# Retention state updates of the sample group: from eight 64-row products in one place to two groups of four 32-row products around and inside gate tiles

## The chip, the cores and the metric

The kernel runs on one core of a Trainium2 chip, as one launch. The metric is the device time of an execution in microseconds (us). Three executions of the kernel before took 1141.17, 1144.89 and 1317.33 us; the median is 1144.89. Engines: TensorE (PE, its weight loads as PEld), VectorE (DVE), ScalarE (ACT), GpSimd (POOL) and SyncE (SP). SP issues the loads from HBM and POOL most stores; each of these queues works in order.

## The reference, cut to what matters

One step of a two-layer trunk: layer 0 is sparse softmax attention, layer 1 is retention, and each is followed by a mixture of experts. There are 256 prompt tokens and a sample group of eight sequences with eight tokens each, width 1024. The change lies in layer 1. Retention has four heads, with keys and queries of 256 and values of 512, and each sequence of the sample group has a state of 256 x 512 per head:

```
q, k, v, g = split(x @ w_in)                     # then rope on q and k
inner = (q k^T) * decay mask
o = inner v + (q state) * cross_decay
new_state = chunk_decay * state + (k * k_decay)^T v
out = (silu(g) * normalised(o) * gain) @ w_out
```

For the sample group new_state is a product over eight tokens, per sequence and head, added to the decayed old state. All eight new states are outputs. The prompt makes a state of its own, from zero.

## The kernel before, in words

The projection w_in of layer 1 comes in twelve units of 512 columns (2 MB each, called ("rin", 0) to ("rin", 11)); 0 to 3 are queries and keys, 4 to 7 the values, 8 to 11 the gate g. A unit is worked on in three token tiles: t = 0 and 1 are the prompt's, t = 2 the sample group's 64 tokens. Each fp32 operand is split in a rounded part and a remainder, so a prompt tile is 24 passes and the sample tile 16 (`project`, line 1160). `high_part` (line 687, ScalarE) rounds a unit into another slot of the ring, and `low_part` (line 698, VectorE) then writes the remainder over the unit in place. Units 8 to 11 all round into the same slot, so `high_part` waits for the last product of the unit before (`HIGH_BEFORE`).

The stretch around the change begins after unit 7 and ends with the output projection's first product. TensorE works there in this order (lines 1541 to 1555): head 0; then for n = 0, 1, 2 the gate tile (n, 0), a set of state updates, the gate tiles (n, 1) and (n, 2), another set, head n + 1, and in the last two rounds one more set; then the three tiles of gate unit 11 with transposes of the gated output among them. In the program gate tile (n, t) is tile t of unit 8 + n; where this text names a tile with a unit's number, as (11, 2), it is tile 2 of unit 11.

A *head* (`head`, line 1502) makes the inner products of a prompt head ("inner"), its final state ("rstate", two banks) and its outputs ("ro", two banks). VectorE masks the inner products and takes the moments of the outputs (line 2512); ahead of the moments it does the remainder of the next gate unit (line 2518). ScalarE rounds that unit (line 1851), copies the prompt state out of its banks, and normalises the outputs with the moments, which frees their banks (line 1860).

A *set* (`state`, line 1475) is one sequence. It has sixteen state passes, (q state) for two 128-row halves of the key dimension and four heads, each writing its 32 rows of one bank (line 1489). Then it has eight update products, (k * k_decay)^T v, of 64 rows by 512 columns, each into a bank of its own (line 1499); two take different halves of the rows. VectorE adds each to the decayed state in the ring, which empties the bank (line 2497), and masks the keys for the next set (line 2490). The updates use four banks in turn, so the fifth product of a set waits until VectorE has emptied the first one's.

States go through two slots of the ring, in turn: SP loads state s once state s - 2 has been stored (line 807), and POOL stores each half of a state after its fourth eviction (line 878).

All eight banks are numbered by hand in `psum_uses` (line 157); `fill` (line 1113) makes a product wait until the use of its bank before has been emptied. The order of work on each engine is the order of the program.

## Time and profile before

| | us |
|---|---|
| median of three executions | 1144.89 |
| lowest and highest | 1141.17, 1317.33 |
| span of the profiled execution, first to last instruction | 1140.0 |
| TensorE busy in it | 1090.0 (96%) |
| VectorE busy | 569.8 (50%) |
| ScalarE busy | 329.8 (29%) |
| mean DMA rate | 280 GB/s |

The profile is of one execution, whose span is known and stands for its own time. Busy time on TensorE is modelled from pipelined matmuls, so a product that waits for a bank between its passes can count as busy. Line numbers are those of the kernel before.

### The profile page before, as it was taken

The numbers are of one execution on the slowest core, as the hardware profiler recorded it, in microseconds if no ns is written. First come the engines' busy times: TensorE is split into PE (matmuls) and PEld (weight loads), VectorE is DVE, ScalarE is ACT, GpSimd is POOL, SyncE is SP. The second block draws the span as 40 slices with busy tenths as digits, with TensorE's granted clock in tenths as the row PEclk, the third lists the DMA queues.
The fourth block names the chain that finished last, engine by engine and source line by source line (L and its number), as shares of the span: only waits on it lengthen the run. The fifth ranks groups of instructions, "written<-read, shape, count | busy, mean of one in ns | idle before, by whom it ended". The sixth has DMA issues, their size and how long they took to land.

```text
span 1140.0 us, 14419 instructions
## 1 busy us (share of the span) xinstructions
PE 1090.0 (96%) x5534; PEld 637.2 (56%) x5534; DVE 569.8 (50%) x1083; ACT 329.8 (29%) x535; POOL 42.6 (4%) x77
## 2 busy tenths in 40 slices
PE   7999999999999999999999999999999999999992
PEld 5877656645443434335888855555787443434330
DVE  5677586646223323228675255648747323333225
ACT  5335256514111111114434324316523211111111
POOL 1300000000000000000000000111000000000000
PEclk9999999999999999999999999999999999999996
DMA  9434371956599999993324459997548699999961
GB/s 322 138 117 151 127 289 73 369 223 270 212 428 381 432 429 427 429 409 122 122 102 146 148 221 332 322 349 262 203 192 320 261 430 406 430 427 430 427 293 47
DMA packets 62890, 319.72 MB, mean 280 GB/s; under 512 B 5026, under 2 KB 5058, under 8 KB 50418
## 3 DMA queue, kind: packets, MB, share of 16 engines
q1 hardware_dynamic: 54386, 288.93, 63.9%
q0 software_dynamic: 8160, 28.80, 6.8%
q10 hardware_dynamic: 288, 1.23, 0.3%
q8 instruction: 38, 0.62, 0.2%
q14 instruction: 18, 0.15, 0.0%
HBM read 296.05 MB, written 22.89 MB: 280 GB/s over the span
## 4 chain that ended last, share of the span: by engine, by line
PE 86%; DVE 6%; DMA 5%; issue 1%; ACT 1%; SPq 0%; POOL 0%; DVEq 0%; ACTq 0%; POOLq 0%
PE bank L1178 30%; PE bank L1006 18%; PE bank L1035 9%; PE bank L966 4%; DMA ring<-in_w_exp_up 3%; PE bank L1499 3%; PE bank L1245 2%; PE bank L978 2%; PE bank L979 1%; PE bank L944 1%; PE bank L1489 1%; PE bank L1516 1%; PE bank L1314 1%; PE bank L1413 1%; PE bank L1399 1%
## 5 line engine op out<-in xcount | busy, mean ns | idle before, releaser
L1178 PE MATMUL bank<-ring_parts,XTt_parts 128*128 128x512 f32 x576 | 181.3, 396 | 0.3 <-DVE ring L2497 0.3
L1178 PE MATMUL bank<-ring_parts 128*128 128x512 f32 x576 | 180.7, 392 | 0.0
L1006 PE MATMUL bank<-ring,XTt 128*64 128x512 f32 x768 | 168.6, 593 | 2.3 <-DMA ring<-in_w_exp_up 2.3
L1178 PEld LDWEIGHTS bank<-ring_parts,XTt_parts 128*128 128x128 f32 x576 | 106.2, 188 | 30.1 <-issue 8.3
L1178 PEld LDWEIGHTS bank<-ring_parts 128*128 128x128 f32 x576 | 107.4, 188 | 24.1 <-issue 1.8
L1006 PEld LDWEIGHTS bank<-ring,XTt 128*64 128x64 f32 x768 | 55.4, 137 | 109.0 <-issue 107.3
L1035 PE MATMUL bank<-ring,arena 128*64 128x512 f32 x512 | 114.8, 601 | 0.6 <-DMA ring<-in_w_exp_down 0.6
L2047 DVE TENSOR_TENSOR arena<-XTt,bank 128x512 f32<-128x512 f32 x16 | 17.3, 1080 | 194.4 <-PE bank L1006 194.4
L707 DVE TENSOR_TENSOR ring_parts<-ring,ring_parts 128x4096 fp32r<-128x4096 f32 x21 | 92.7, 4420 | 22.8 <-ACT ring_parts L696 22.8
L696 ACT ACTIVATE ring_parts<-ring 128x4096 fp32r<-128x4096 f32 (+1 forms) x29 | 84.3, 2913 | 12.6 <-DMA ring<-in_w_in_ret 6.7
L1668 ACT ACTIVATE arena<-bank 128x512 f32<-128x512 f32 (+6 forms) x116 | 53.5, 489 | 89.1 <-PE bank L1178 49.8
L1035 PEld LDWEIGHTS bank<-ring,arena 128*64 128x64 f32 x512 | 36.7, 138 | 70.7 <-issue 64.9
L2035 DVE TENSOR_TENSOR Xt<-Xt,bank 128x512 f32<-128x512 f32 (+1 forms) x96 | 59.8, 678 | 20.4 <-PE bank L979 19.7
L2065 DVE SCALAR_TENSOR_TENSOR arena_parts<-bank,arena,arena_parts 128x512 fp32r<-128x512 f32 x32 | 24.0, 751 | 88.5 <-ACT arena_parts L1637 88.5
L1178 PE MATMUL bank<-ring_parts,arena_parts 128*128 128x512 f32 x256 | 60.8, 396 | 0.6 <-DVE arena_parts L2565 0.6
L1006 PE MATMUL bank<-arena,XTt 128*64 128x512 f32 x256 | 56.3, 592 | 0.0
L1637 ACT ACTIVATE arena_parts<-bank,arena 128x512 fp32r<-128x512 f32 x32 | 22.0, 688 | 116.8 <-PE bank L1035 116.8
L1178 PEld LDWEIGHTS bank<-ring_parts,arena_parts 128*128 128x128 f32 x256 | 47.7, 188 | 12.1 <-issue 0.8
L1694 ACT ACTIVATE arena<-bank 128x512 f32<-128x512 f32 (+1 forms) x32 | 18.3, 574 | 97.2 <-PE bank L1178 86.0
L2497 DVE SCALAR_TENSOR_TENSOR ring<-ring,bank 128x512 f32<-128x512 f32 x64 | 39.0, 681 | 13.0 <-PE bank L1499 13.0
L966 PEld LDWEIGHTS bank<-arena_parts 128*128 128x128 f32 x320 | 38.9, 188 | 9.1 <-issue 8.9
L966 PE MATMUL bank<-arena_parts 128*128 128x256 f32 x320 | 41.7, 287 | 0.0
(263 smaller groups left out, 1288.9 us busy)
## 6 DMA issues: line engine op xcount, KB each, us to landing
ring<-in_w_exp_down SPq DMA_DIRECT2D x32, 2048.0 KB, 13.8
ring<-in_w_exp_up SPq DMA_DIRECT2D x32, 2048.0 KB, 14.8
ring<-in_w_exp_gate SPq DMA_DIRECT2D x16, 2048.0 KB, 14.4
arena<-in_w_exp_gate SPq DMA_DIRECT2D x16, 2048.0 KB, 19.5
ring<-in_w_in_ret SPq DMA_DIRECT2D x12, 2048.0 KB, 9.4
ring<-in_state_ret SPq DMA_DIRECT2D x16, 1024.0 KB, 6.7
out_state_s<-ring POOLq DMA_DIRECT2D x16, 1024.0 KB, 6.1
ring<-in_w_in_attn SPq DMA_DIRECT2D x5, 2048.0 KB, 8.2
```

Of the source, the lines that this page charges most:

```text
L696: act.activation(rounded(key)[:, k], weights(key)[:, k], ACT.Copy).then_inc(second_high if d == 2 else high_ready, 1)
L707: dve.tensor_tensor(single(weights(key)), weights(key), rounded(key), ALU.subtract).then_inc(low_ready, 1)
L966: last = pe.matmul(bank[b][:, c * 256:(c + 1) * 256], single(x[:, t, d]), to, start=(t == i == 0), stop=(t == 2))
L978: pe.matmul(bank[b][0:r, :], to, single(ys[:, half]), start=True, stop=False)
L1006: last = pe.matmul(ps[64 * j:64 * j + 64, :], xs[:, k, x0:x0 + 64], w[:, k, :], start=(k == 0), stop=(k == KC - 1))
L1035: last = pe.matmul(ps[64 * j:64 * j + 64, :], hT[:, k, 64 * j:64 * j + 64], expert_slot(4 + j)[:, k, h * 512:(h + 1) * 512], start=(k == 0 ...
L1178: last = pe.matmul(ps[:, 0:width], x(t, a, k), w[c][:, k, 0:width], **at)
L1499: pe.matmul(ps[:, :], kd[own, h, c * 128:(c + 1) * 128], v[own, 2, h, :], start=True, stop=True).then_inc(full(("update", s, j)), 1)
L1668: return act.activation(out, in_, ACT.Copy)
L2035: dve.tensor_tensor(y, y, ps[0:r, :], ALU.add).then_inc(free, 1)
L2065: dve.scalar_tensor_tensor(out=single(yslow[:, half]), in0=ps[:, :], scalar=gs, in1=single(ys[:, half]), op0=ALU.mult, op1=ALU.subtract).t ...
L2497: dve.scalar_tensor_tensor(out=st[:, 2 * h + c, :], in0=st[:, 2 * h + c, :], scalar=GAMMA8[h], in1=ps[:, :], op0=ALU.mult, op1=ALU.add).th ...
```

## The change

The eight update products of a set become two groups of four, one for each 128-row half of the key dimension. The four products of a group are the four heads: each has 32 rows (four sequences by eight tokens) in a row group of its own and writes a bank of its own, 2 to 5. For this ScalarE spreads keys and values of the sample group to the four row groups ahead of time (`KK`, `VV`), instead of copying them to the other half of the rows, and VectorE masks the keys two sets ahead in two buffers (`KD`).

A set's first half (its eight state passes, then its group of products) now stands directly ahead of a gate tile, behind the wait for that unit's remainder where the tile is the unit's first, and its second half in the middle of that tile. Set 0 is laid around head 0's products. The sets stand at the tiles that `STATE_AT` names, so none is left beside heads 1 to 3. The loads of states 3 and 5 move ahead of those of gate units 10 and 11, and state 0's store ahead of head 0's prompt state. A state's halves are now halves of the key dimension (`state_rows`), each with its own semaphore. VectorE's remainder of the next gate unit stays behind the inner products and ahead of the moments. The banks are numbered anew; the third tile of a gate unit, of unit 11 too, uses bank 0 in place of bank 2.

```diff
-          + [("rin", u) for u in range(8)] + [("state", 0), ("rin", 8), ("state", 1), ("rin", 9), ("state", 2)]
-          + [("rin", 10), ("state", 3), ("state", 4), ("rin", 11), ("state", 5), ("state", 6), ("state", 7), ("rout", 0)]
+          + [("rin", u) for u in range(8)] + [("state", 0), ("rin", 8), ("state", 1), ("rin", 9), ("state", 2), ("state", 3)]
+          + [("rin", 10), ("state", 4), ("state", 5), ("rin", 11), ("state", 6), ("state", 7), ("rout", 0)]
...
-STATES = [(0, 1), (2, 3, 4), (5, 6, 7)]
+STATE_AT = {(0, 0): 1, (0, 2): 2, (1, 0): 3, (1, 1): 4, (2, 0): 5, (2, 1): 6, (2, 2): 7}
...
-    def state(s, last=False):
-        for j in range(8):
-            take(("update", s, j), ((5, 0, 1, 2) if last else (3, 4, 5, 2))[j % 4])
-
-    def head(h):
-        take(("inner", h), 0)
-        take(("rstate", h, 0), 1)
-        take(("rstate", h, 1), 2)
-        take(("ro", h, 0), 3)
-        take(("ro", h, 1), 4)
+    def update(s, c):
+        for h in range(RH):
+            take(("update", s, 4 * c + h), 2 + h)
 
     take(("sinner",), 1)
     take(("so", 0), 6)
     take(("so", 1), 7)
-    head(0)
+    update(0, 0)
+    take(("inner", 0), 1)
+    take(("rstate", 0, 0), 0)
+    update(0, 1)
+    take(("rstate", 0, 1), 1)
+    take(("ro", 0, 0), 0)
+    take(("ro", 0, 1), 2)
     for n in range(4):
-        take(("rin", 8 + n, 0), 0)
+        for t in range(3):
+            s = STATE_AT.get((n, t))
+            if s is not None:
+                update(s, 0)
+            take(("rin", 8 + n, t), (0, 1, 0)[t])
+            if s is not None:
+                update(s, 1)
         if n < 3:
-            state(STATES[n][0])
-        take(("rin", 8 + n, 1), 1)
-        take(("rin", 8 + n, 2), 2)
-        if n < 3:
-            state(STATES[n][1])
-            head(n + 1)
-            for i in STATES[n][2:]:
-                state(i, True)
+            take(("inner", n + 1), 1)
+            for c in range(2):
+                take(("rstate", n + 1, c), 2 + c)
+            for t in range(2):
+                take(("ro", n + 1, t), 4 + t)
...
-    k8 = np.exp((DSEQ - 1 - i % DSEQ)[:, None, None] * lg[None, None, :]) * ks
-    c["ksel"] = np.where((i[:, None] % SAMPLE // DSEQ == np.arange(NSEQ)[None, :])[:, :, None], k8, 0).reshape(128, -1)
+    k8 = np.exp((DSEQ - 1 - i % DSEQ) * lg[i // 32]) * ks
+    c["kmask"] = np.where(i[:, None] % 32 // DSEQ == np.arange(4)[None, :], k8[:, None], 0)
...
-        kd = part(D).rearrange("p (h d) -> p h d", h=RH)
+        KD = part(512).rearrange("p (b d) -> p b d", b=2)
+        KK = part(512).rearrange("p (g d) -> p g d", g=2)
+        VV = slot(3)[:, LOW_X:SLOT].rearrange("p (g n) -> p g n", g=2)
...
-            return states[s, 2 * half:2 * half + 2].rearrange("h (c p) n -> p (h c) n", p=128)
+            return states[s, :, 128 * half:128 * half + 128, :].rearrange("h p n -> p h n")
...
+                                     state_rows(A["state_ret"][0], u, half)).then_inc(state_in[u % 2][half], 16)
...
+            store_state(0)
             store_prompt_state(0)
             for n in range(3):
-                store_state(STATES[n][0])
-                store_state(STATES[n][1])
+                for t in range(3):
+                    if (n, t) in STATE_AT:
+                        store_state(STATE_AT[n, t])
...
-            def state(s):
+            def state(s, c):
                 g = s // 4
-                if s == 0:
+                if s == c == 0:
                     wait_emptied(pe, "sinner")
                     pe.wait_ge(qm_ready, 1)
                     for h in range(RH):
                         values_there(h, 2)
-                if s % 4 == 0:
+                if s % 4 == c == 0:
                     for h in range(RH):
                         pe.matmul(so[g][32 * h:32 * h + 32, :], innS[0:64, h, 32 * g:32 * g + 32], v[0:64, 2, h, :], start=True, stop=False)
-                wait_landed(pe, ("state", s))
+                pe.wait_ge(state_in[s % 2][c], 16 * (s // 2 + 1))
                 st = weights(("state", s))
-                for c in range(2):
-                    for h in range(RH):
-                        last = pe.matmul(so[g][32 * h:32 * h + 32, :], QM[:, 2 * h + c, s, :], st[:, 2 * h + c, :],
-                                         start=False, stop=(s % 4 == 3 and c == 1))
-                if s % 4 == 3:
+                for h in range(RH):
+                    last = pe.matmul(so[g][32 * h:32 * h + 32, :], QM[:, 2 * h + c, s, :], st[:, 4 * c + h, :],
+                                     start=False, stop=(s % 4 == 3 and c == 1))
+                if s % 4 == 3 and c == 1:
                     last.then_inc(full(("so", g)), 1)
-                if s == 0:
-                    pe.wait_ge(twice_ready, 3)
-                pe.wait_ge(kd_ready, s + 2)
-                for j in range(8):
-                    h, c, own = update_of(j)
-                    ps = fill(("update", s, j))
-                    pe.matmul(ps[:, :], kd[own, h, c * 128:(c + 1) * 128], v[own, 2, h, :],
-                              start=True, stop=True).then_inc(full(("update", s, j)), 1)
-
-            def head(h):
+                if s == c == 0:
+                    pe.wait_ge(spread_ready, 1 + RH)
+                if c == 0:
+                    pe.wait_ge(kd_ready, s + 2)
+                banks = [fill(("update", s, 4 * c + h)) for h in range(RH)]
+                for h in range(RH):
+                    own = slice(32 * h, 32 * h + 32)
+                    pe.matmul(banks[h][:, :], KD[own, s % 2, c * 128:(c + 1) * 128], VV[own, g, :],
+                              start=True, stop=True).then_inc(full(("update", s, 4 * c + h)), 1)
+
+            def inner(h):
...
+            def prompt_state(h, c):
+                ps = fill(("rstate", h, c))
+                for t in range(2):
+                    last = pe.matmul(ps[:, :], kt[:, t, h, c * 128:(c + 1) * 128], v[:, t, h, :], start=(t == 0), stop=(t == 1))
+                last.then_inc(full(("rstate", h, c)), 1)
+
+            def outputs(h):
...
+                s = STATE_AT.get((n, t))
+                if s is not None:
+                    state(s, 0)
+                project(fill(("rin", 8 + n, t)), t, x_parts, parts(("rin", 8 + n)),
+                        lines=None if s is None else lambda i: state(s, 1) if i == 2 else None).then_inc(full(("rin", 8 + n, t)), 1)
...
-            head(0)
+            state(0, 0)
+            inner(0)
+            prompt_state(0, 0)
+            state(0, 1)
+            prompt_state(0, 1)
+            outputs(0)
             for n in range(3):
-                gate(n, 0)
-                state(STATES[n][0])
-                gate(n, 1)
-                gate(n, 2)
-                state(STATES[n][1])
-                head(n + 1)
-                for s in STATES[n][2:]:
-                    state(s)
+                for t in range(3):
+                    gate(n, t)
+                inner(n + 1)
+                for c in range(2):
+                    prompt_state(n + 1, c)
+                outputs(n + 1)
...
+            def spread_keys():
+                act.wait_ge(rk_ready, 12)
+                for g in range(2):
+                    for h in range(RH):
+                        last = copy(KK[32 * h:32 * h + 32, g, :], kt[32 * g:32 * g + 32, 2, h, :])
+                last.then_inc(spread_ready, 1)
...
+            def spread_values(h):
+                wait_emptied(act, "rin", 4 + h, 2)
+                for g in range(2):
+                    last = copy(VV[32 * h:32 * h + 32, g, :], v[32 * g:32 * g + 32, 2, h, :])
+                last.then_inc(spread_ready, 1)
...
+                    spread_keys()
+                elif n > 4:
+                    spread_values(n - 5)
+            spread_values(3)
...
             def keys_of(s):
-                if s == 0:
-                    dve.wait_ge(twice_ready, 1)
+                if s < 2:
+                    dve.wait_ge(spread_ready, 1)
                 else:
-                    wait_full(dve, "update", s - 1, 7)
-                dve.tensor_tensor(kd, kt[:, 2], ksel[:, s, :].unsqueeze(2).to_broadcast([128, RH, RQ]), ALU.mult).then_inc(kd_ready, 1)
-
-            def state(s):
+                    wait_full(dve, "update", s - 2, 7)
+                dve.tensor_scalar(KD[:, s % 2, :], KK[:, s // 4, :], kmask[:, s % 4:s % 4 + 1], None, ALU.mult).then_inc(kd_ready, 1)
+
+            def state(s, c):
                 st = weights(("state", s))
-                for j in range(8):
-                    h, c, _ = update_of(j)
+                for h in range(RH):
+                    j = 4 * c + h
                     ps = wait_full(dve, "update", s, j)
-                    dve.scalar_tensor_tensor(out=st[:, 2 * h + c, :], in0=st[:, 2 * h + c, :], scalar=GAMMA8[h], in1=ps[:, :],
+                    dve.scalar_tensor_tensor(out=st[:, j, :], in0=st[:, j, :], scalar=GAMMA8[h], in1=ps[:, :],
                                              op0=ALU.mult, op1=ALU.add).then_inc(freed(("update", s, j)), 1)
-                if s < NSEQ - 1:
-                    keys_of(s + 1)
+                if c and s < NSEQ - 2:
+                    keys_of(s + 2)
...
             keys_of(0)
-            head(0)
+            keys_of(1)
+            state(0, 0)
+            inner(0)
+            state(0, 1)
+            outputs(0)
             for n in range(3):
-                gate(n, 0)
-                state(STATES[n][0])
-                gate(n, 1)
+                for t in range(3):
+                    s = STATE_AT.get((n, t))
+                    if s is not None:
+                        for c in range(2):
+                            state(s, c)
+                    if t < 2:
+                        gate(n, t)
                 half(n)
-                state(STATES[n][1])
-                head(n + 1)
-                for s in STATES[n][2:]:
-                    state(s)
+                inner(n + 1)
+                low_part(dve, NIN + 8 + n + 1)
+                outputs(n + 1)
```

## Rows read from the trace of the kernel before

**Rows 1.** The page: the chain that ended last, share of the span by engine.

```profile
PE 86%; DVE 6%; DMA 5%; issue 1%; ACT 1%; SPq 0%; POOL 0%; DVEq 0%; ACTq 0%; POOLq 0%
```

**Rows 2.** Four stretches: length, busy per engine (instructions), TensorE clock, DMA share, GB/s.

```profile
657.20:688.50 31.30, 31.15 (x143) 19.25 (x142) 13.78 (x23) 6.64 (x10) 2.63 (x4) 1.00 0.69 251
688.50:724.00 35.50, 35.50 (x151) 20.21 (x150) 20.96 (x30) 11.54 (x12) 4.14 (x6) 1.00 0.86 308
724.00:767.40 43.40, 43.23 (x191) 22.65 (x190) 26.96 (x39) 11.43 (x12) 5.65 (x8) 1.00 0.98 352
767.40:804.90 37.50, 37.34 (x168) 22.15 (x168) 30.56 (x44) 23.80 (x26) 4.15 (x6) 1.00 0.72 269
```

**Rows 3.** TensorE in order of time, 688 to 708: start, us, line, operation, count.

```profile
688.51 1.92 PE L1489 MATMUL bank<-ring,arena 128*32 128x512 f32 x16
690.37 4.82 PE L1499 MATMUL bank<-arena 64*128 64x512 f32 x16
695.11 1.13 PE L1505 MATMUL bank<-arena 128*128 128x256 f32 x4
...
702.45 0.74 PE L1178 MATMUL bank<-ring_parts,XTt_parts 128*128 128x512 f32 x2
...
708.11 1.92 PE L1489 MATMUL bank<-ring,arena 128*32 128x512 f32 x16
```

**Rows 4.** TensorE, set 0: its score products, and its update passes in windows of growing length.

```profile
671.62 1.06 PE L1484 MATMUL bank<-arena 64*32 64x512 f32 x8
...
674.47 1.13 PE L1499 MATMUL bank<-arena 64*128 64x512 f32 x4
...
674.47 1.99 PE L1499 MATMUL bank<-arena 64*128 64x512 f32 x8
```

**Rows 5.** The chain of waits from 655 on, in order of time: start, us, what.

```profile
665.39 0.86 PE bank L1523 x2
...
679.29 9.29 PE bank L1178 x40
...
742.13 3.69 DVE ring L2497 x6
```

**Rows 6.** ScalarE in order of time; in brackets the idle time before and what ended it.

```profile
650.73 3.63 ACT L696 ACTIVATE ring_parts<-ring 128x4096 fp32r<-128x4096 f32 x1 [6.67 <-DMA ring<-in_w_in_ret]
...
668.04 1.45 ACT L1860 ACTIVATE arena<-bank,arena 128x512 f32<-128x512 f32 x2 [0.43 <-DVE arena L2509]
...
690.62 3.62 ACT L696 ACTIVATE ring_parts<-ring 128x4096 fp32r<-128x4096 f32 x1
...
704.94 1.45 ACT L1860 ACTIVATE arena<-bank,arena 128x512 f32<-128x512 f32 x2 [0.44 <-DVE arena L2509]
...
791.29 0.30 ACT L1846 ACTIVATE arena<-arena,epst 128x2 f32<-128x2 f32 x1 [2.43 <-DVE arena L2504]
...
799.62 0.60 ACT L1880 ACTIVATE arena<-bank 128x512 f32<-128x512 f32 x1
```

**Rows 7.** VectorE in order of time: the sample group's scores, and a gate unit's remainder.

```profile
659.44 0.42 DVE L2481 TENSOR_TENSOR arena<-bank,arena 64x256 f32<-64x256 f32 x1
...
697.98 4.41 DVE L707 TENSOR_TENSOR ring_parts<-ring,ring_parts 128x4096 fp32r<-128x4096 f32 x1
```

**Rows 8.** Lines 810 (state loads) and 881 (state stores), 1 MB each: issue to landing.

```profile
DMA to landing us min/median/max: 5.2/6.7/8.3
...
DMA to landing us min/median/max: 4.6/6.1/7.4
```

**Rows 9.** VectorE: product with gate tile (11, 0), and the halves of tile (11, 2).

```profile
800.26 0.69 DVE L2535 TENSOR_TENSOR arena<-arena 128x512 f32<-128x512 f32 x1 [2.74 <-ACT arena L1880]
...
807.53 0.69 DVE L2540 TENSOR_TENSOR arena<-arena,bank 64x512 f32<-64x512 f32 x1
```

**Rows 10.** Two stretches around the start of the first experts, columns as in rows 2.

```profile
308.00:311.50 3.50, 1.59 (x10) 0.62 (x6) 1.03 (x1) 0.60 (x1) 0.00 (x0) 1.00 1.01 431
311.50:314.90 3.40, 3.40 (x11) 1.18 (x11) 0.93 (x4) 0.53 (x2) 0.00 (x0) 0.50 1.04 443
```

36 lines of the change are left out of this document (9 added, 27 removed).

## The prediction

> **What bounds the kernel now.** I read the page's chain of waits first: seven eighths of the span lie on TensorE [rows 1]. The change touches one stage, so I cut that stage at three points that recur, the last product of the gate tiles of projection units 8, 9 and 10 (call them G0, G1, G2), and end it at the first product of the output projection, R. Before, the four intervals take 31.3, 35.5, 43.4 and 37.5 us, 147.7 in all [rows 2]; TensorE is booked busy throughout, the clock is full, and the DMA engines are at 98% in the third interval, at 352 GB/s. "Busy" hides waits inside an instruction, so I looked next at how one set of state updates runs. From its first state product to the next other work a set takes 695.11 - 688.51 = 6.60 us: 1.86 for the sixteen state passes, 4.74 for the sixteen update passes [rows 3]. The first pairs are fast: four passes (two products, each in its own half of the rows) end 1.13 us after they start, eight after 1.99 [rows 4]. All sixteen need 4.82 [rows 3]. The rest is the pace of the evictions: the chain hands over from the update products to VectorE, which evicts six in 3.69 us, 0.61 each [rows 5]. So a set is slow on TensorE because VectorE empties its banks, and TensorE stands in line.
>
> The second thing to see is what follows each G. The gate units 8 to 11 share one slot for the rounded weights, so ScalarE can round the next unit only after G: it starts at 690.62, 2.1 us after G0, behind two small steps for the sample half of the gate, and takes 3.62 [rows 6]. VectorE then forms the remainder in 4.41 [rows 7]. Back to back that is G + 2.1 + 3.6 + 4.4 = G + 10.2 us (with handovers) before the next gate tile may start. Before, TensorE has a whole set (6.6) and a head (inner products, prompt state, outputs: 695.11 to 702.45, 7.34 [rows 3]) to do in that time, 13.9 us. VectorE, busy with evictions, starts the remainder only at 697.98, it ends at 702.39, and TensorE goes on at 702.45. That cover is exact now. In the chain after it, VectorE's moments and ScalarE's normalisation free the two output banks 4.0 us after the remainder ends (706.39, the end of the second row of [rows 6] at 704.94); today a gate tile runs meanwhile.
>
> **What the change does to a set.** Each set becomes two half sets. The eight state passes of one cost 1.0 us (a group of eight with the same 32 columns ends after 1.06 [rows 4]). The four update products have 32 rows each, and occupy all four row groups, in two rounds. The trace has no 32-row product. The bounds: as fast as a pair, 0.97 us to the next start (1.13 less the overlap that [rows 4] shows between 1.13 and 1.99), or one after another, four times the 0.86 that a product with 128 rows takes in the chain [rows 5], 3.44. I take 1.05, the pair and a change of shape, because the pair shows that row groups run beside each other. The Trainium skill, "TensorE: Matmul & The Clock Gate", section "Measured speedup vs the span model", gives four row tiles 3.07 times the rate of one after another; by it a group of four would be an estimated 1.12 us, and the sixteen groups 1.1 us dearer. No run here shows it; the pairs in the trace agree in kind.
>
> A half set is then 2.05, I use 2.0; a second break in a gate tile costs 0.2 for the change between shapes. Eight sets fall from 8 x 6.60 = 52.8 to 16 x 2.0 + 8 x 0.2 = 33.6 us: **19.2 us less on TensorE**. The evictions themselves (64 x 0.6) stay, under half a gate tile each: four end some 3.5 us after the products' start (1.1 + 2.4), and TensorE reaches the next group after 1.05 + 2.83 + 1.0 = 4.9 in a long tile, 3.9 in a short one. Where that cover is gone the difference is waited.
>
> **What is late next.** Times below are set from TensorE's stretches (first gate tile of a unit 5.66, from 702.45 to 708.11; the other two 9.29 [rows 3, 5]).
>
> Interval 1. Set 0 comes first, and its first products need the masked scores, which VectorE finishes at 659.86, behind its weight remainder [rows 7]; TensorE is there some 1.1 us after the stretch's start at 657.2 and waits 1.7. Then 1.0 + 3 sets (12.0) + a head (7.34). Set 1's first group needs bank 2, now held by head 0's second output until ScalarE has normalised it, 3.2 us after that product ends (665.39 + 0.86 to 668.04 + 1.45 [rows 5, 6]); a state half covers 1.0, so 2.4 are waited. With the tiles (14.95 + 0.4) and the scores (1.07) the interval is 40.9, not 31.3, because two more sets moved into it.
>
> Intervals 2 and 3. Between G and the next unit only the head is left, 7.4 us against 10.2: a wait of 2.8. The wait for the remainder stands ahead of the half set too, so nothing fills it. Then sets 3 and 5 need banks 4 and 5, which hold the head's outputs until 4.0 us after the remainder; less 1.0 for the state half, 3.0 more. Interval 2: 10.2 + 4.05 + 1.05 + 5.86 + 2.0 + 1.0 (scores of the second group) + 4.0 + 9.49 = 37.65. Interval 3: the same without that 1.0, with a third set (4.0) and a break (0.2), 40.85, and a wait for set 7. Its slot is set 5's: eviction, 0.3 to issue, 6.1 for the store, 6.7 for the load (medians, [rows 8]) bring the second half at about the time it is wanted, with the longest of both 2.8 late; I take 1.0. So 41.85.
>
> Interval 4. No set is left to cover the head's end, and a chain on ScalarE and VectorE sets R: remainder at G2 + 10.2, outputs normalised + 4.0, rounding of the output weights + 3.6, then sample deviation to silu of gate tile (11, 0), 791.29 to 800.22, + 8.93 [rows 6]. The last unit's tiles now use banks 0, 1, 0, so tile (11, 2) waits for that silu, where before it had bank 2. R needs bank 0 again, freed when VectorE has added the halves: 800.26 to 807.53 + 0.69, 7.96 later [rows 9]. That is 34.75 with handovers, against 37.5.
>
> The four give 40.9 + 37.65 + 41.85 + 34.75 = 155.15, **7.5 us more than before**: 19.2 saved, about 27 of new waits. TensorE takes its work in order, so behind each of these waits the gate tile queues, behind that ScalarE's silu, VectorE's product with it, and the next G.
>
> **Edits at nothing.** ScalarE's sixteen spreading copies (some 0.6 us each, for three larger ones) lie in its idle time, such as the 6.67 ahead of 650.73 [rows 6]; without that cover they would delay a rounding by some 6 us. Keys masked two ahead take VectorE less than the 1.2 us per set of before. SP now asks for state 3 ahead of unit 10, whose slot comes free only at G0, and for state 5 ahead of unit 11, whose slot comes free at G1; both states' slots are let go earlier, so nothing is held up. On POOL state 0's store passes head 0's prompt state, whose buffer is wanted again only a head later. A semaphore for each half lets a half set start when its own half has landed. After R everything is as before and moves with R.
>
> **The clock.** It fell to 1.2 GHz (0.50) once where TensorE had been busy only 1.59 of 3.5 us [rows 10]. Around units 9 and 10 TensorE would wait twice for 3 us with 1 us between, and in interval 4 for some 4 twice. One such stretch of 3.4 us costs at most 1.7. None to five: 0 to 8.5; I take 4.
>
> **Sum.** 1140.0 (the profiled span) + 7.5 + 4 = 1151.5. The shown runs lie 1.1 (lowest) and 4.9 (median) above that span, so about 1154.
>
> **Rivals.**
> *The waits don't come (faster).* Place: between G and the next unit. If the remainder and the output banks are ready when the head ends, intervals 2 and 3 lose 5.8 each and the clock stays: 1136 to 1138; if the tail chain hides too, the full 19.2: 1122 to 1126. It decides at 7.4 us from G to remainder; the rows give 10.2 from three steps that each start on the one before. For it: VectorE has fewer evictions there. 15%.
> *The four products don't run together.* Each group 3.44 for 1.05, 16 x 2.4 = 38 more, all on the path: about 1190. Against it: the pairs. 4%.
> *DMA becomes the bound.* At 352 GB/s and 98% [rows 2], states 4 and 7 come later than the medians say, each by up to a transfer (6.7), or the clock falls at every wait: 1163 to 1172. 14%.
> *Nothing changes:* evictions still pace TensorE, and the waits equal the gain: 1142 to 1147, part of the forecast's lower end.
>
> **Chances.** Forecast (1142 to 1163) 67%, the rivals as above. The range 1139 to 1167 leaves out the fuller forms of each rival, some 2 in 10. Against a bound of 2% (1122 and 1168, what a measurement of this kernel can tell from no change): faster 3%, within 87%, slower 10%.
>
> **What would show it.** Update groups that last about 1 us, with no eviction ahead of the fifth product. TensorE idle ahead of the first product of units 9, 10, 11, released by the weight remainder; ahead of the update groups of sets 1, 3, 5, released by ScalarE's normalisation; ahead of tile (11, 2) and of R. I am wrong if G to the next unit is well under 10 us, if a group takes over 1.3, or if the largest wait is for state loads.

## The result, and the profile after

The changed kernel is slower by 1.6%: a median of 1163.52 us, ratio of runs to the kernel before 1.0158, 95% interval [1.0129, 1.0186]. Of its four executions one was disturbed (2749 us): the median counts it, the ratio leaves it out, and the median of the other three is 1161.86 us. Run again beside other kernels it took 1162.15 us, 1.0149 [1.0127, 1.0172]. The forecast was 1154 us, range 1139 to 1167. The profiled execution has a span of 1163.5 us, against 1140.0 before. These 23.5 us are more than the times differ by (1.58% is 18), because the span before is close to that kernel's lowest time (1141.17 us) and the span after belongs to the longest of the three (1165.18). A second trace of the changed kernel spans 1161.0, with the same stage (165.8 us).

The stage starts at 658.74 (1.5 us later than before); G0, G1, G2 and R lie at 705.41, 745.29, 789.16 and 824.10. The four intervals and the rest of the span in the trace after, columns as in [rows 2] (length; busy of TensorE, its weight loads, VectorE, ScalarE, GpSimd; clock; DMA share; GB/s):

```profile
658.74:705.41 46.67, 42.48 (x208) 21.69 (x208) 22.18 (x41) 8.52 (x13) 4.90 (x7) 0.89 0.87 297
705.41:745.29 39.88, 33.94 (x159) 18.45 (x158) 20.45 (x33) 11.31 (x12) 4.87 (x7) 0.91 0.82 291
745.29:789.16 43.87, 38.15 (x184) 19.51 (x182) 23.66 (x37) 11.19 (x12) 4.88 (x7) 0.92 0.78 282
789.16:824.10 34.94, 27.25 (x103) 19.38 (x102) 23.77 (x33) 24.14 (x28) 1.85 (x3) 0.88 0.60 207
824.10:1163.50 339.40, 311.23 (x1482) 162.99 (x1482) 131.38 (x238) 63.38 (x92) 3.74 (x7) 0.95 0.76 317
```

The chain that ended last, which was 86% TensorE's in [rows 1], from the page after:

```profile
PE 81%; DVE 7%; DMA 5%; ACT 3%; issue 3%; SPq 0%; POOL 0%; DVEq 0%; ACTq 0%; POOLq 0%
```

Together the four intervals ("the stage") are 165.4 us against 147.7 in [rows 2], and what follows R is 339.4 against 335.1 (1140.0 - 804.9). Three columns stand out. TensorE's busy time in the four falls from 147.2 to 141.8 although the stage takes longer, so TensorE stands idle now, about 23.5 us. And the granted clock, 1.00 throughout before, is 0.88 to 0.92. DMA, 98% in the third interval of before, is at 78%.

Where TensorE stands idle is told by its waits in the trace after, between 655 and 860 us (line, what it waited for, us in total, times, longest):

```profile
PE bank L1501 <- ACT arena L1879: 6.0, 2, 3.0
PE bank L1490 <- DVE ring_parts L709: 5.6, 2, 2.9
PE bank L1180 <- DVE arena L2560: 4.1, 1, 4.1
PE bank L1180 <- DVE ring_parts L709: 2.8, 1, 2.8
PE bank L1501 <- issue: 2.3, 1, 2.3
PE bank L1486 <- DVE arena L2165: 1.9, 1, 1.9
PE bank L1180 <- ACT arena L1899: 0.7, 1, 0.7
...
```

L1486 are the sample group's score products, L1490 the state passes, L1501 the groups of four, L1180 the gate and output tiles, L709 the weight remainder, L1879 the normalisation, L1899 silu, L2560 VectorE's sum of the halves of tile (n, 2). Two names need care. The group that waits for "issue" is set 1's: it starts at 681.21, when the normalisation that holds bank 2 has ended (681.11). The score products start at 661.74, when VectorE has masked the scores (661.54); L2165 is the work just ahead of that. No row has an eviction (L2516) as what was waited for ahead of an update group: the evictions are hidden. TensorE in order of time around G0 (start, us, line; in brackets idle time and what ended it):

```profile
697.26 1.07 PE L1490 MATMUL bank<-ring,arena 128*32 128x512 f32 x8
698.26 1.14 PE L1501 MATMUL bank<-ring,arena 32*128 32x512 f32 x8
699.33 2.12 PE L1180 MATMUL bank<-ring_parts 128*128 128x512 f32 x8
...
705.41 1.03 PE L1507 MATMUL bank<-arena 128*128 128x256 f32 x4
...
711.87 1.02 PE L1528 MATMUL bank<-arena 128*128 128x512 f32 x2
715.82 1.06 PE L1490 MATMUL bank<-ring,arena 128*32 128x512 f32 x8 [2.93 <-DVE ring_parts L709]
719.90 2.09 PE L1501 MATMUL bank<-ring,arena 32*128 32x512 f32 x8 [3.01 <-ACT arena L1879]
```

A state half takes 1.00 us (697.26 to 698.26) and a group 1.07 (to 699.33), where the whole set took 6.60 in [rows 3]. After G0 the head ends 7.5 us later, and the next unit starts at G0 + 10.41. VectorE's remainder that it waits for, in order of time:

```profile
711.34 4.43 DVE L709 TENSOR_TENSOR ring_parts<-ring,ring_parts 128x4096 fp32r<-128x4096 f32 x1 [3.68 <-ACT ring_parts L698]
```

It starts 5.9 us after G0, with VectorE idle for 3.68 us ahead of it until ScalarE has rounded the unit; in [rows 7] it started 9.5 us after G0 (688.5), because evictions stood before it. So from G to the next unit it is 3.5 us less (10.41 for 13.95), with no idle time left between rounding, remainder and unit, and TensorE's cover has become 6.5 us shorter (7.5 for 13.9): the difference is the wait.

The last row of TensorE above lasts 2.09 us where the same eight passes lasted 1.14 at 698.26. The clock had fallen. Stretches of the trace after (length, TensorE busy, clock, DMA share, GB/s):

```profile
706.00:716.80 10.80, 7.87 (x29) 1.00 0.93 328
716.80:723.60 6.80, 3.79 (x16) 0.50 0.87 339
723.60:757.80 34.20, 30.24 (x147) 1.00 0.85 295
757.80:764.60 6.80, 5.04 (x15) 0.50 0.36 139
```

After the waits for the remainders of units 9 and 10 TensorE runs at the lower level, 1.2 GHz, during the wait that comes next and for the start of the gate tile behind it; at unit 11 the stretch begins in the wait itself. From 658.7 to 829.5 the trace has 37.5 us at 0.50, in six stretches, each of which begins in or just behind a wait; before, it had none there.

### The profile page after: what moved, and what is told of

It is laid out like the page before. It is cut to its first block, busy times and chain, and to the rows that moved or that the text cites. A ratio compares the mean times of both kernels' runs of the same rounds, so it can differ in the third digit from the quotient of the medians.

```text
span 1163.5 us, 14457 instructions
## 1 busy us (share of the span) xinstructions
PE 1090.0 (94%) x5534; PEld 635.2 (55%) x5534; DVE 564.0 (48%) x1083; ACT 334.8 (29%) x548; POOL 42.5 (4%) x77
## 4 chain that ended last, share of the span: by engine, by line
PE 81%; DVE 7%; DMA 5%; ACT 3%; issue 3%; SPq 0%; POOL 0%; DVEq 0%; ACTq 0%; POOLq 0%
PE bank L1180 29%; PE bank L1008 18%; PE bank L1037 9%; PE bank L968 3%; DMA ring<-in_w_exp_up 3%; PE bank L1247 2%; PE bank L980 2%; PE bank L1501 2%; ACT ring_parts L698 2%; PE bank L946 1%; PE bank L981 1%; PE bank L1490 1%; PE bank L1316 1%; PE bank L1415 1%; PE bank L1401 1%
## 5 line engine op out<-in xcount | busy, mean ns | idle before, releaser
L1180 PE MATMUL bank<-ring_parts,XTt_parts 128*128 128x512 f32 x576 | 187.7, 407 | 2.8 <-DVE ring_parts L709 2.8
L1180 PE MATMUL bank<-ring_parts 128*128 128x512 f32 x576 | 184.6, 397 | 0.7 <-ACT arena L1899 0.7
L1180 PEld LDWEIGHTS bank<-ring_parts,XTt_parts 128*128 128x128 f32 x576 | 109.7, 195 | 38.9 <-issue 12.9
L1180 PEld LDWEIGHTS bank<-ring_parts 128*128 128x128 f32 x576 | 108.7, 191 | 28.7 <-issue 4.9
L2066 DVE TENSOR_TENSOR arena<-XTt,bank 128x512 f32<-128x512 f32 x16 | 17.3, 1079 | 195.0 <-PE bank L1008 195.0
L709 DVE TENSOR_TENSOR ring_parts<-ring,ring_parts 128x4096 fp32r<-128x4096 f32 x21 | 92.8, 4421 | 37.5 <-ACT ring_parts L698 37.5
L1180 PE MATMUL bank<-ring_parts,arena_parts 128*128 128x512 f32 x256 | 63.4, 409 | 4.8 <-DVE arena L2560 4.1
L2516 DVE SCALAR_TENSOR_TENSOR ring<-ring,bank 128x512 f32<-128x512 f32 x64 | 39.7, 682 | 42.1 <-PE bank L1501 42.1
L1180 PEld LDWEIGHTS bank<-ring_parts,arena_parts 128*128 128x128 f32 x256 | 49.8, 196 | 17.0 <-issue 5.4
## 6 DMA issues: line engine op xcount, KB each, us to landing
ring<-in_w_exp_down SPq DMA_DIRECT2D x32, 2048.0 KB, 13.8
```

Of the source, the lines that this page charges most:

```text
L709: dve.tensor_tensor(single(weights(key)), weights(key), rounded(key), ALU.subtract).then_inc(low_ready, 1)
L1180: last = pe.matmul(ps[:, 0:width], x(t, a, k), w[c][:, k, 0:width], **at)
L2516: dve.scalar_tensor_tensor(out=st[:, j, :], in0=st[:, j, :], scalar=GAMMA8[h], in1=ps[:, :], op0=ALU.mult, op1=ALU.add).then_inc(freed(("u ...
```

## The experiments

Two theories stood at the beginning. **A:** the waits are as long as forecast, and what the forecast missed is the clock that falls behind them. **B:** the waits are worth what they are, and something else (the groups themselves, or ScalarE's and VectorE's chain) sets the time.

**Waits filled.** `warm` multiplies the identity by constants (128 x 512, a result that nobody reads), into a bank that the next use overwrites:

```diff
+                    warm(fill(("rstate", 0, 0)), 2)
                     wait_emptied(pe, "sinner")
...
                     pe.wait_ge(kd_ready, s + 2)
+                    if s == 1:
+                        warm(fill(("rin", 8, 1)), 2)
+                    elif s in (3, 5):
+                        warm(fill(("rin", 9 if s == 3 else 10, 0)), 3)
...
                 if t == 0:
+                    if n:
+                        warm(fill(("rin", 8 + n, 0)), 3)
                     pe.wait_ge(low_ready, NIN - 1 + 8 + n)
...
+                        if u == kh == i == 0:
+                            warm(fill(("proj", 1, 0, 1)), 4)
```

> The changed kernel, with products of no use (128 x 512, about 0.86 us each) put ahead of the new waits: two ahead of set 0, two ahead of set 1's first group, three ahead of the waits for the remainders of units 9, 10 and 11, three ahead of the groups of sets 3 and 5 that wait for the output banks, four ahead of the output projection. They lie inside the waits, so they cost little themselves (at most 0.3 us a place). Theory: the waits let the clock fall, and the fall is what the forecast under-sized; TensorE stays at 1.00 in the stage, where the changed kernel shows 37.5 us at 0.50. The waits themselves stay as long as they are. Intervals 1 to 4 then come near the forecast without its clock term (40.9, 37.7, 41.9, 34.8 against 46.7, 39.9, 43.9, 34.9), and the time falls by 9 to 12 us, to 1151 to 1155. Rival: the groups of 32 rows or the smaller share of work lower the clock, whatever stands in the waits; the stretches at 0.50 stay and the time with them, 1161 to 1166.

Measured: 1157.84 us, 1.0125 [1.0102, 1.0147]. The intervals of its trace:

```profile
656.82:698.65 41.83, 41.45 (x215) 20.92 (x215) 21.79 (x41) 8.51 (x13) 4.90 (x7) 1.00 0.92 332
698.65:736.78 38.13, 37.54 (x171) 19.82 (x170) 20.46 (x33) 11.31 (x12) 4.87 (x7) 1.00 0.86 302
736.78:780.28 43.50, 41.23 (x195) 20.45 (x194) 23.67 (x37) 11.19 (x12) 4.88 (x7) 1.00 0.84 298
780.28:816.78 36.50, 32.84 (x117) 22.03 (x116) 24.47 (x34) 25.50 (x29) 1.85 (x3) 0.91 0.50 170
```

Three intervals stay at 1.00 and are 4.8, 1.8 and 0.4 us shorter than after, with 32-row groups in all of them: the rival falls. In the times the gain is 4.3 us against the changed kernel's second set of runs, and the two intervals overlap; the stage of the traces is the clearer sign (160.0 us for 165.4 and 165.8). The gain is less than the 9 to 12 expected, because the third interval now waits for state 7's load, and the fourth, where nothing was put ahead of tile (11, 2), waits there with a stretch at 0.50 behind it. From the waits of this trace, tile (11, 2) and state 7:

```profile
PE bank L1180 <- ACT arena L1908: 2.6, 1, 2.6
PE bank L1491 <- DMA ring<-in_state_ret: 1.9, 1, 1.9
```

**Tile (11, 2) in a bank of its own.**

```diff
-            take(("rin", 8 + n, t), (0, 1, 0)[t])
+            take(("rin", 8 + n, t), (0, 1, 2 if n == 3 else 0)[t])
```

> The changed kernel, with the last sample tile of the gate, (11, 2), in bank 2 in place of bank 0. Theory: the output projection's first product waits 4.1 us, and tile (11, 2) 0.7, because they share bank 0 with tile (11, 0) in turn; in bank 2 the tile does not wait for tile (11, 0)'s silu, its own silu and the product with it come earlier, and the output projection waits about 0 to 1; with the wait goes the stretch at 0.50 that follows it (822.6 to 829.5). Together 4 to 6.5 us less than the changed kernel: 1157 to 1160. Rival: the chain of remainder, normalisation, rounding of the output weights, silu and the last products of VectorE sets the output projection, not the bank; the wait only changes its name, and the time stays within 1.5 us of the changed kernel's.

Measured: 1157.80 us, 1.0118 [1.0096, 1.0140], 4.4 less than the changed kernel in its second comparison (by the ratios 3.5, their intervals overlap). The trace decides for the theory in the stage: R waits 0.4 us, tile (11, 2) not at all, no stretch at 0.50 follows, and the fourth interval is 28.9 us for 34.9 and 35.2:

```profile
789.29:818.21 28.92, 25.71 (x103) 18.49 (x102) 18.03 (x25) 22.25 (x24) 1.85 (x3) 0.94 0.62 218
```

**Both together**, so that the forecast can be read without its clock term:

> The changed kernel with both earlier edits: products of no use in the waits, and tile (11, 2) in bank 2. With the waits filled alone, tile (11, 2) waited 2.57 us for bank 0, the transposes ahead of it 0.82, and the clock then stood at 0.50 for 6.83 us. Theory: with the bank of its own the tile waits no longer, no stretch at 0.50 is left in the stage, and the four intervals come to 154 to 157 us against 160.0 with filled waits alone, about what the forecast said without its clock term (155.2); the time falls to 1152 to 1155. Rival: ScalarE and VectorE set the end of the stage whatever the bank; the wait moves to the output projection and the time stays at 1156 to 1159.

Measured: 1154.68 us, 1.0083 [1.0053, 1.0112].

```profile
660.02:701.84 41.82, 41.44 (x216) 20.93 (x216) 21.98 (x41) 8.52 (x13) 4.91 (x7) 1.00 0.94 332
701.84:739.99 38.15, 37.56 (x171) 19.82 (x170) 20.44 (x33) 11.31 (x12) 4.88 (x7) 1.00 0.88 312
739.99:782.53 42.54, 41.22 (x195) 20.45 (x194) 23.66 (x37) 11.19 (x12) 4.89 (x7) 1.00 0.80 292
782.53:814.26 31.73, 29.98 (x117) 19.85 (x116) 20.79 (x29) 23.89 (x27) 1.85 (x3) 1.00 0.61 210
```

The whole stage runs at 1.00 and takes 154.2 us; time and stage lie where the theory had them. The first three intervals are 0.9, 0.5 and 0.7 us longer than forecast (40.9, 37.65, 41.85). The fourth can't be set against the forecast: its tile (11, 2) has another bank, and the four products of no use ahead of R now fill hardly any wait, so they cost some 3 us themselves (an estimate: 31.7 us for the 28.9 above):

```profile
811.16 3.67 PE L1128 MATMUL bank<-com 128*128 128x512 f32 x8 [0.68 <-ACT arena L1908]
```

Of the two theories A is borne out: with the waits filled the clock stays up, and three intervals come within 0.9 us of the forecast without its clock term.

**One wait and its fall**, taken away with useful work: head 0 begins with what has nothing to wait for.

```diff
-            state(0, 0)
             inner(0)
             prompt_state(0, 0)
+            state(0, 0)
+            prompt_state(0, 1)
             state(0, 1)
-            prompt_state(0, 1)
             outputs(0)
```

VectorE's order and two of head 0's banks follow.

> The changed kernel, with head 0 begun by its inner products and the first half of its prompt state and set 0's halves behind them; every other wait stays. It prices one wait and the fall of the clock behind it. Theory: the wait of 1.86 us goes, and head 0 with set 0 takes 12.8 us as with filled waits, not 16.1; 1.9 + 3.2, so 4 to 5.5 us less than the changed kernel: 1156 to 1159. Rival: the clock falls at the next wait all the same and stays down longer there (set 1's group, 2.3 us), so only the wait itself is saved: 1160 to 1162.

Measured: 1161.83 us, 1.0156 [1.0129, 1.0182]: nothing gained, against the theory, though the stage in the trace was 4.1 us shorter. So the changed kernel was timed again, then this one.

> The changed kernel once more, beside the others, because the kernel that only loses the wait at the start measured the same although its stage is 4.1 us shorter in the trace (161.3 us against 165.4): its profiled run reached the stage 2.0 us later. Theory: the stage's trace is right and the rest is scatter ahead of the stage; the median of more runs of the changed kernel then lies at 1163 to 1167, its ratio to before at 1.016 to 1.020. Rival: the saving at the start is given back after the stage in every run; the median lies at 1160 to 1162.5.

Measured: 1162.15 us; by its own number the rival's. Its trace has a stage of 165.8 us again, from 656.59 to 822.39.

> The changed kernel without the wait at the start, once more. Its stage is 4.1 to 4.5 us shorter in its trace than in two traces of the changed kernel (161.3 us against 165.4 and 165.8), its times are the same (1161.8 against 1162.2), and in its profiled run TensorE reached the stage at 660.8 us, where the two others reach it at 658.7 and 656.6. Theory: what lies ahead of the stage scatters by some 4 us from run to run, through short stretches at 0.50 there, and this hid the gain; with more runs the time falls to 1157.5 to 1160.5 and a second trace shows a stage of 161 to 162 us. Rival: the start of the stage comes later whenever head 0 is begun so, and nothing is gained: the trace shows a start at 660 or later again, and the time stays at 1161 to 1163.

Measured: 1158.00 us, 1.0118 [1.0091, 1.0145]. The stage begins at 657.61 this time; its first interval:

```profile
657.61:700.06 42.45, 39.37 (x208) 20.59 (x208) 21.84 (x41) 8.52 (x13) 4.90 (x7) 0.96 0.94 326
```

4.2 us less than after, and the time falls by as much (1162.2 to 1158.0). Of the two sets of runs the second agrees with the trace; why the first came out 3.8 us longer is not settled beyond this, that TensorE reached the stage 3.2 us later in its profiled run, with more time at 0.50 ahead of it. The eleven executions of both sets have a median of 1160.2, against 1162.0 for the changed kernel's eight, so in the time a gain of the whole 4 us is not shown. In the stage a wait of 1.9 us cost some 4.2: 1.1 is idle time (set 1's group waits 0.75 longer now), and 3.1 is busy time of the same 208 passes (42.48 to 39.37), the clock.

**The groups at the old places**: the first half of the change alone, every set where it had been.

```diff
-STATE_AT = {(0, 0): 1, (0, 2): 2, (1, 0): 3, (1, 1): 4, (2, 0): 5, (2, 1): 6, (2, 2): 7}
+STATES = [(0, 1), (2, 3, 4), (5, 6, 7)]
...
+            def both(s):
+                for c in range(2):
+                    state(s, c)
...
+                gate(n, 0)
+                both(STATES[n][0])
+                gate(n, 1)
+                gate(n, 2)
+                both(STATES[n][1])
+                head(n + 1)
+                for s in STATES[n][2:]:
+                    both(s)
```

Loads, stores and banks are in the old order too: the two groups of a set use the same four banks, 3, 4, 5, 2, and for a set behind a head 5, 0, 1, 2.

> Only the first half of the change: four 32-row products beside each other, keys and values spread, but every set back where it was before (both halves of a set directly behind each other, two or three sets between the same gate tiles and heads, old order of loads, of stores and of banks with the four banks 2 to 5 for every set's updates). Theory: TensorE now reaches its second group 1.0 us after the first group's products, and VectorE needs 4 x 0.6 to empty the banks, so a set is still paced by evictions: about 5.6 us for 6.6 where two sets stand beside each other, eight sets 6 to 10 us less; the heads' cover for the remainder is what it was before, so the 2.8 us waits for it and the stretches at 0.50 are gone. Time 1135 to 1140, faster than before by 0.4 to 0.9%. Rival 1: the row groups themselves cost the time (the clock, or products that are slower in some places than the 1.07 us per group seen); then it is slower than before, 1150 to 1165. Rival 2: evictions pace the sets as wholly as before and nothing is gained: 1143 to 1147.

Measured: 1144.54 us, 1.0014 [0.9997, 1.0031]. My theory was wrong and the second rival right: no gain. (The sentence on banks 2 to 5 in the expectation is not what the edit does.) One set of its trace, and its waits:

```profile
707.07 1.06 PE L1488 MATMUL bank<-ring,arena 128*32 128x512 f32 x8
708.07 1.14 PE L1499 MATMUL bank<-ring,arena 32*128 32x512 f32 x8
709.14 1.07 PE L1488 MATMUL bank<-ring,arena 128*32 128x512 f32 x8
711.85 1.14 PE L1499 MATMUL bank<-ring,arena 32*128 32x512 f32 x8 [1.65 <-DVE ring L2517]
```
```profile
PE bank L1499 <- DVE ring L2517: 13.3, 8, 1.8
PE bank L1178 <- DVE ring L2517: 2.8, 2, 1.4
PE bank L1499 <- DVE arena L2561: 1.5, 3, 0.5
```

The set lasts 5.85 us for 6.60, and what it saves is handed on: 13.3 us of waits ahead of the second groups, 2.8 ahead of gate tiles whose bank the last set's evictions still hold (0.3 before), 1.5 for bank 2, until VectorE has added the halves of a tile (n, 2). Its whole stage (length, busy of TensorE, its weight loads, VectorE, ScalarE, GpSimd, clock, DMA share, GB/s):

```profile
656.60:804.45 147.85, 129.91 (x649) 74.80 (x649) 86.88 (x137) 55.41 (x63) 16.58 (x24) 0.99 0.82 299
```

TensorE is booked 129.9 us, 17.3 less than before, and stands idle for 17.9. Faster products alone are worth nothing where VectorE's evictions are in the way.

**A set around every head**, none behind the wait for a remainder:

```diff
-STATE_AT = {(0, 0): 1, (0, 2): 2, (1, 0): 3, (1, 1): 4, (2, 0): 5, (2, 1): 6, (2, 2): 7}
+STATE_AT = {(0, 1): 1, (1, 1): 3, (2, 1): 5, (2, 2): 6}
+HEAD_STATE = [0, 2, 4, 7]
...
+            def head(h):
+                state(HEAD_STATE[h], 0)
+                inner(h)
+                prompt_state(h, 0)
+                state(HEAD_STATE[h], 1)
+                prompt_state(h, 1)
+                outputs(h)
```

The places are not all that differs from the changed kernel: the loads of states 3 and 5 stand behind those of units 10 and 11 again, VectorE's remainder goes ahead of the second half's evictions, and the gate tiles take three banks in turn, so tile (11, 2) has one of its own.

> The changed kernel with other places: a set around every head (0, 2, 4, 7, its halves ahead of the inner products and between the two halves of the prompt state, as the change does with set 0 only), the other four sets ahead of and inside the tiles (8, 1), (9, 1), (10, 1) and (10, 2), so none stands behind the wait for a unit's remainder; banks numbered so that the outputs leave banks 0 and 1 and the gate tiles use 2, 0, 1; VectorE's remainder goes ahead of the second half's evictions. Theory: a head with a set lasts about 7.4 + 2 + 2 = 11.4 us, more than the 10.2 from the last tile of a unit to the next remainder, so the 2.8 us waits and those for the output banks go, and with them most of the time at half clock; the saving of the groups (52.8 to some 33 us on TensorE) then shows, less waits of some 5 us and the chain ahead of the output projection: 1133 to 1139, below both kernels. Rival 1: VectorE, with evictions beside the head, is late with the inner products or the remainder, and the waits come back at another place: 1145 to 1160. Rival 2: the loads of states 4 to 7 become the wait: 1140 to 1150, with TensorE idle ahead of a set's first state passes.

Measured: 1134.63 us, 0.9921 [0.9900, 0.9941], faster than both, as the theory said. What each of these edits gives was not tried apart, except that the bank of tile (11, 2) took 6 us from the fourth interval above; loads were hardly waited for in the changed kernel (at most 0.3 us in its two traces). The rows of the remainder and of the normalisation are gone from its waits. The largest left are state 7's load, the gated output's own remainders ahead of the output projection, and the start:

```profile
PE bank L1491 <- DMA ring<-in_state_ret: 2.1, 2, 1.4
PE bank L1181 <- DVE arena_parts L2586: 2.1, 2, 1.1
PE bank L1487 <- DVE arena L2166: 2.0, 1, 2.0
```

**And head 0 begun as above**, which takes away the last of these:

> The kernel with a set around every head (1134.6 us), with head 0 begun by its inner products and the first half of its prompt state, and set 0's halves behind them; nothing else. In that kernel TensorE waits 1.96 us at the start of the stage for VectorE's masked scores, and then runs 6.83 us at 0.50; from the first masked-score product to the end of head 0 it takes 15.7 us, where the kernel with filled waits takes 12.8. Theory: work that has nothing to wait for fills the wait, the clock stays at 1.00, and both terms are saved: 1.9 + 2.9, so 3.5 to 5 us less, 1130 to 1131.5. Rival: what comes earlier then waits for a state load or for a remainder later in the stage, which have their own pace; under 1.5 us less, 1133 to 1135.

Measured: 1128.86 us, 0.9868 [0.9843, 0.9893]: 15.3 us less than before, the best of all; 5.8 less than without that edit, a little over what the theory allowed.

```profile
660.49:693.78 33.29, 33.29 (x176) 18.53 (x175) 17.88 (x33) 8.52 (x13) 4.16 (x6) 1.00 0.91 328
693.78:725.28 31.50, 31.16 (x151) 17.38 (x150) 19.39 (x30) 11.42 (x12) 4.12 (x6) 1.00 0.95 350
725.28:762.05 36.77, 36.77 (x191) 18.30 (x190) 23.81 (x38) 11.44 (x12) 4.88 (x7) 1.00 0.93 337
762.05:794.31 32.26, 28.64 (x134) 18.25 (x135) 22.61 (x32) 22.45 (x24) 3.36 (x5) 1.00 0.79 304
```

The stage takes 133.8 us, 13.9 less than in [rows 2], at full clock. TensorE is booked 129.9 us in it, as in the kernel with the old places; it stands idle 4.0 us for 17.9.

**Groups twice.** Is TensorE the bound there?

```diff
+                for i in range(2):
                     for h in range(RH):
...
+                        if i: last.then_inc(full(("update", s, 4 * c + h)), 1)
```

> The fastest kernel so far (1128.9 us; sets around the heads, scores first) with every group of four 32-row products issued twice, the second time over the same banks, so that only what the groups cost on TensorE is doubled: 16 x 1.07 = 17.1 us. Theory: with the evictions hidden TensorE is the bound of the stage, so a group costs on the path what it takes on TensorE, and what the groups save there against the pairs is really saved; 13 to 17 us more (up to 3 us are taken in by the waits for state 7's load and ahead of the output projection): 1142 to 1146. Rival: VectorE's evictions and the chain of remainders set the pace as in the old places; under 6 us more, 1129 to 1135.

Measured: 1141.72 us, 0.9986 [0.9971, 1.0001], 12.9 us more (by the ratios 13.5). The stage grows by 11.0 (660.46 to 805.23), and state 7's waits, 2.2 us, are gone. Two groups in one, in its trace:

```profile
698.13 2.00 PE L1509 MATMUL bank<-ring,arena 32*128 32x512 f32 x16
```

The second group costs 2.00 - 1.14 = 0.86, so 16 of them 13.8, and 11.6 less the 2.2 that the load's wait took in, against 11.0 measured. What a group costs is on the path, as the theory said; the size is at or just under the lower end of its range, because I had doubled the change of shape too, which is paid once.

## Why the prediction was right, and where not

**The sign, the rough size and the places of the waits were right.** (The range, 1139 to 1167, held either sign; that the kernel would be slower is what the forecast of 1154 said.) Forecast against the trace after: start 1.7 and 1.86; set 1's bank 2.4 and 2.33; remainders 2.8 each and 2.93, 2.71, 2.84; output banks 3.0 each and 3.01 twice. A group took 1.07 for 1.05. (The Trainium skill, "TensorE: Matmul & The Clock Gate", section "Measured speedup vs the span model", had given the estimate 1.12; the trace has 1.07.) The lower bound of 0.97 for a pair is misread: by [rows 4] eight passes end 0.86 after four (1.99 - 1.13), and 0.86 is what a second group cost; the sum does not use it. Of the 19.2 us to be saved on TensorE two traces show 17.3 and 17.4 (129.9 booked for 147.2, at full clock or nearly so), and the waits took more back: TensorE's idle time in the stage grew by 23.1 where the forecast had about 27. These two errors partly cancel, which is luck. State 7's load, taken at 1.0, was not waited for after; with the clock kept up it was 0.95 to 1.9.

**The term that was mis-sized is the clock, taken at 4.** The step that failed said that "none to five" short stretches would come. There were 37.5 us at 0.50 in and just behind the stage, more than twice what five such stretches make (17 us): every wait of 1.9 us and more had one in it or just behind it, also the two that I had not counted for it, at the start and ahead of set 1's group. Its price: against the trace with all waits filled and the bank mended, intervals 1 to 3 are 4.9, 1.7 and 1.3 us longer, 7.9 together (8.9 without that trace's wait of 0.95 for state 7). By booked time it is 11.9 in the whole stage (141.8 us for passes that take 129.9 at full clock), but what falls in interval 4 does not show: it is as long as forecast, 34.94 for 34.75 with 8 us at 0.50, because the forecast's chain on ScalarE and VectorE, with bank 0 used in turn, sets R there:

```profile
816.02 3.94 PE L1180 MATMUL bank<-ring_parts 128*128 128x512 f32 x16 [0.71 <-ACT arena L1899]
824.10 8.26 PE L1180 MATMUL bank<-ring_parts,arena_parts 128*128 128x512 f32 x24 [4.14 <-DVE arena L2560]
```

The chain's own steps put tile (11, 2) at 815.9 and R at 823.9 (G2 at 789.16, then 10.2 + 4.0 + 3.6 + 8.93, then 7.96).

**"After R everything is as before" was wrong**, by 4.3 us. The stretch from R to the end before, against the last row of the first table of this text:

```profile
804.90:1140.00 335.10, 306.99 (x1483) 160.80 (x1481) 134.78 (x243) 63.90 (x93) 3.77 (x7) 0.97 0.78 324
```

TensorE's idle time is the same (28.1 and 28.2 us); the 4.3 are booked time of the same passes (311.23 for 306.99), at a clock of 0.95 for 0.97. The stretch at 0.50 that begins in R's wait runs on to 829.5, into the output projection. And the experts of layer 1 have two such stretches after where they had one before; the second (length, TensorE busy, clock, DMA share, GB/s):

```profile
932.00:935.30 3.30, 1.39 (x9) 1.00 1.04 447
935.30:938.70 3.40, 3.40 (x9) 0.50 0.97 414
```

All kernels with new places for the sets take 337.3 to 339.6 us after R, the fastest one too, and the two with the old places 335.1 and 335.4; in each of the slower ones TensorE's booked time is longer. A stretch at R is not needed for it: the kernel with tile (11, 2) in bank 2 has none there, takes 339.1, and has 10.2 us at 0.50 in the experts. So the clock is what the traces show; why it falls more often in the experts was not tried and stays open.

The span of 1163.5 is 12.0 over the forecast's 1151.5. With what comes after R the clock's term is 7.9 + 4.3 = 12.2 for 4, 8.2 more; 1.5 is the later start of the stage, 2.1 the first three intervals with full clock, 0.2 the fourth. The later start is scatter: in the second trace of the changed kernel the stage starts at 656.59, 0.6 earlier than before.

**The rivals.** "The waits don't come" fell: 10.4 us from G to the next unit against 10.2 forecast, with 7.5 of cover. "Don't run together" fell by the 1.07. "DMA becomes the bound" was half right: its transfers were not late, but its other limb, that the clock falls at every wait, is what happened; the medians 1161.9 and 1162.2 lie at the upper end of the forecast's 1142 to 1163, just under that rival's 1163 to 1172, so at 14% I gave it too little. "Nothing changes" fell here, with no eviction ahead of a group; it is what the groups at the old places did (1144.5). What none of my rivals held is that the gain was there to be had: with the same groups, in other places and banks, it is 1.3%.

## What to carry to other kernels

When an edit makes a stage's work shorter, look for what that work had been covering: here a chain of 10.2 us on two other engines, fixed at both ends, over which a set and a head had fitted exactly. Put the shortened work where the chain needs cover, and count with each new wait on TensorE the work that runs at half clock behind it: waits of 23.5 us came with another 8 us of slow clock in the stage, and 4 more behind it. Try the faster operation apart from its placement: alone it was worth nothing, with the change's places it cost 1.6%, with other places and banks it gained 1.3%.

## What the runs showed that I had not expected

- Four 32-row products beside each other cost what one product with all 128 rows costs: 0.86 us for 512 columns, in fp32, at full clock; 1.07 with the change of shape.
- The length of a wait alone does not tell whether the clock falls. At the start of the stage waits of 1.86 and 1.72 us (the two traces of the changed kernel) were followed by a stretch at 0.50. Six of 1.62 to 1.65, and shorter ones beside them, were not in the first three intervals of the kernel with the old places, all at 1.00; there it fell once, at 786.2, in the second of two waits of 1.81 and 1.42. One of 1.90 for state 7's load, in the kernel with filled waits, was followed by none. In the experts two waits of 1.1 and 0.8 us close together, 105 to 111 us after R, were followed by a stretch at 0.50 in the changed kernel and by none before.
- Products whose result nobody reads, in the waits, made the stage of a kernel 5 us shorter in its trace (160.0 for 165.4 and 165.8) and its median 4.3 us (1157.84 against 1162.15), though the intervals of the two ratios overlap.
